# Inputs of a two-layer MoE decoder step stored in the order in which the chip holds them

## The chip, the core and the metric

The kernel runs on one core of a Trainium2 chip. The metric is the device time of one execution in microseconds, as the median of several runs. The arrays are written to the chip's memory (HBM) before the launch, and the host's work on them isn't part of the time. TensorE (PE) multiplies matrices into PSUM; VectorE (DVE), ScalarE (ACT) and GpSimd (POOL) work on data in SBUF, which has 128 partitions; 16 DMA engines move data between HBM and SBUF, fed by queues that SyncE (SP), ScalarE and GpSimd issue to.

## The reference, cut to what matters

520 tokens (512 of a prompt, 8 of a batch that decodes) of 1024 features go through two layers. Everything is float32.

```python
# layer one: gated short convolution
gb, gc, xh = split(x @ a_w_in, 3)               # a_w_in: 1024 x 3072
y = (gb * causal_dwconv(gc * xh, buf, conv_w)) @ a_w_out
# layer two: RG-LRU with a convolution of width 4, then @ b_w_out
# after each mixer, and again after each MoE: x = layer_norm(ALPHA * x + y)
# MoE of each layer: 32 experts, top group, top two experts of a token
hmid = silu(xb @ w_gate[e]) * (xb @ w_up[e])    # w_gate, w_up: 1024 x 512
out = hmid @ w_down[e]                          # w_down: 512 x 1024
```

## The kernel before, in words

**Opening.** The tokens come in as rows, 104 tokens to a tile, into `C`; tiles 0, 1 and most of 4 on SP's queue (`prompt_in`, L558), tiles 2 and 3 and the decoding tokens on ACT's. PE first runs 12 products of the identity (`warm`, L764), then turns each tile by 8 transposes (`first_turn`, `turn_tile`, L756), and DVE and ACT copy the turned tiles into `xT`, which holds features by partition (L1559, L1315). 67 rows of parameters and states come in through ACT's queue in 13 transfers (`rows_in`), are turned by PE (L784) and copied to `feat` (L1590).

**Layer one's input product.** `a_w_in` is cut into 8 column tiles c of 3 parts j (the three outputs of the split), 128 columns each. A tile c has one slot of a ring of 10 slots of 16 KB per partition; `input_piece0(c, j, done)` loads one part (512 KB, L542), in runs of 128 floats. Part 1 of tiles 0 and 1 is multiplied plainly, 16 products each (`conv_product`, `product`, L740). The other 11 pairs of parts (`UNITS`) are done by a seven-product scheme of Strassen's kind: DVE makes sums of the tokens (`token_sums`, L1567 to L1570) and of the weights (`weight_sums(u)`, L1582 to L1585), and PE takes seven groups of 4 products for a unit (`fast_part(u, i)`, L799). Group 0 of unit 0 needs no sums; group 1 waits for them. Unit 0 needs parts 2 and 0 of tiles 0 and 1, since the wait on a slot counts its transfers. After `weight_sums(0)` DVE goes on to the parameter rows (softplus of lambda, `state_taps`, some 7 us of small operations) and `weight_sums(1)`.

**Experts.** After the output product (L843), the router and the ordering of the tokens, the 32 experts of a layer are run one by one, each on 64 rows: gate and up (`project`, L1107), a turn of the hidden rows (L1131), down (`down`, L1143). For every second expert in the middle PE also chooses the rows itself (L1072, L1083); for the others GpSimd gathers them (L675), two experts ahead. Each expert has three matrices of 2 MB, one slot of the ring each. SP loads them in order (`expert` on SP, L538; those of the last expert in halves, L535 and L536), each as soon as PE has freed its slot (`freed`, `room`). Gate and up are read in runs of 16 KB per partition. Down is read as two runs of 8 KB per partition, one from each half of the matrix.

Of the kernel before, what the change touches and what calls it, by code (L numbers as in the profile page):

```python
# [9 lines left out]
ACT = mybir.ActivationFunctionType  # L10
# [64 lines left out]
FIRST_BANK = (0, 2, 4, 6, 0)  # L75
# [3 lines left out]
FIRST_ORDER = (0, 2, 1, 3, 4)  # L79
# [58 lines left out]
def unit_dmas(pos):  # L138

    if pos < 2:  # L140
        return 2
    if pos - RING in SPLIT:
        return 3 if pos - RING in POS_EXP else 2
    if pos < U_IN[0]:
        return 3
    return 2 if POS_IN[1] <= pos < POS_OUT[1] else 1
# [40 lines left out]
def build(nc, a, outs):  # L187
    y_prompt, y_sample, na_p, na_s, nb_p, nb_s, nh_p, nh_s = outs
    with ExitStack() as ctx:
# [50 lines left out]
        xfull = C[:, 0:NT * D].rearrange("p (i d) -> p i d", i=NT)  # L240
        xtok = C[:TT, 0:NT * D].rearrange("p (i d) -> p i d", i=NT)
        rowt = Bt[:NROW, 0:D]

# [80 lines left out]
        def weight_part(c, j, k):  # L324
            w = ring[:, ring_slot(c), :W3].rearrange("p (k j q) -> p k j q", k=KT, j=3)
            return w[:, k * KH:(k + 1) * KH, j, :]
# [41 lines left out]
        x_in = sems("x_in", NT)  # L368
# [6 lines left out]
        setup_mm = sem("setup_mm")  # L375
        setup_dve = sem("setup_dve")
        setup_act = sem("setup_act")
# [97 lines left out]
        w_in0 = a["a_w_in"][0].rearrange("(k p) (j m q) -> p k j m q", k=KT, j=3, m=KT)  # L475
# [6 lines left out]
        downs = [a["moe_w_down"][l].rearrange("e (h p k) n -> e p h (k n)", h=2, k=2) for l in L]  # L482
# [19 lines left out]
        def _(sp):  # L502
# [5 lines left out]
            def expert(l, pos, e):  # L508
                for u, w in enumerate((gates, ups, downs)):
                    s = ring_slot(pos + u)  # L510
                    if pos + u - RING in SPLIT:
                        half = KT * FE // 2
                        if pos + u - RING in POS_EXP:
                            sp.wait_ge(freed, freed_after(pos + u - RING) - 2)
                            sp.dma_start(ring[:, s, :half // 2], w[l][e][:, :half // 2]).then_inc(loaded[s], 16)
                            sp.wait_ge(freed, freed_after(pos + u - RING) - 1)
                            sp.dma_start(ring[:, s, half // 2:half], w[l][e][:, half // 2:half]).then_inc(loaded[s], 16)
                        else:
                            sp.wait_ge(freed, freed_after(pos + u - RING) - 1)
                            sp.dma_start(ring[:, s, :half], w[l][e][:, :half] if u < 2 else w[l][e][:, 0, :]  # L520
                                         ).then_inc(loaded[s], 16)
                        room(pos + u)
                        sp.dma_start(ring[:, s, half:], w[l][e][:, half:] if u < 2 else w[l][e][:, 1, :]
                                     ).then_inc(loaded[s], 16)
                        continue
                    room(pos + u)
                    if pos + u == POS_EXP[1] + RING - 1:
                        sp.wait_ge(x1_out, 16 * 2 * DEPTH)
                        sp.wait_ge(row_in, 16 * (13 + 3 * DEPTH))
                    out = ring[:, s, :] if u < 2 else ring[:, s, :].rearrange("p (h n) -> p h n", h=2)  # L530
                    if e == END and u > 0:
                        half = KT * FE // 2
                        first, second = ((w[l][e][:, :half], w[l][e][:, half:]) if u == 1
                                         else (w[l][e][:, 0, :], w[l][e][:, 1, :]))
                        sp.dma_start(ring[:, s, :half], first).then_inc((last_up, last_down)[u - 1], 16)  # L535
                        sp.dma_start(ring[:, s, half:], second).then_inc(loaded[s], 16)  # L536
                        continue
                    sp.dma_start(out, w[l][e]).then_inc(loaded[s], 16)  # L538

            def input_piece0(c, j, done):  # L540
                out = ring[:, ring_slot(c), :W3].rearrange("p (k j q) -> p k j q", k=KT, j=3)
                sp.dma_start(out[:, :, j, :], w_in0[:, :, j, c, :]).then_inc(done, 16)  # L542
# [14 lines left out]
            def prompt_in(i):  # L557
                sp.dma_start(xfull[:, i, :], a["x_prompt"][0, i * TT:i * TT + P, :]).then_inc(x_in[i], 16)  # L558

            prompt_in(0)  # L560
            prompt_in(1)
            sp.dma_start(xtok[:LAST, NT - 1, :], a["x_prompt"][0, SEQ - LAST:, :]).then_inc(x_in[NT - 1], 16)
            input_piece0(0, 1, first_in[1])
# [4 lines left out]
            for l in L:  # L568
                if l == 0:
                    for c in range(2, KT):  # L570
                        for j in range(3):
                            input_piece0(c, j, loaded[ring_slot(c)])
# [48 lines left out]
        def _(pool):  # L621
# [41 lines left out]
            for l in L:  # L663
# [4 lines left out]
                pool.wait_ge(row_in, 16 * (13 + 3 * (l + 1)))  # L668
# [67 lines left out]
        def _(pe):  # L736
# [8 lines left out]
            def first_turn(i):  # L745
                pe.wait_ge(x_in[i], 16 if i < NT - 1 else 32)
                if i == NT - 1:
                    pe.wait_ge(setup_dve, 1)
                    pe.wait_ge(setup_act, 1)
                turn_tile(xtok[:, i, :], (FIRST_BANK[i], FIRST_BANK[i] + 1)).then_inc(setup_mm, 1)  # L750

# [14 lines left out]
            def conv_product(c, j, n, hf, first=False):  # L766
# [3 lines left out]
                               lambda k: ring[:, s, (k * 3 + j) * P:(k * 3 + j + 1) * P],  # L770
                               lambda k: xT[:, k, hf * HALF:(hf + 1) * HALF], first=first)

            pe.wait_ge(consts, CONSTS)
            warm(WARM)
            for i in FIRST_ORDER:
                first_turn(i)
            pe.wait_ge(setup_dve, NT)
            pe.wait_ge(setup_act, NT)
            pe.wait_ge(first_in[1], 16)
            conv_product(0, 1, 0, 0)  # L780
            conv_product(0, 1, 0, 1).then_inc(mm_in[0], 1)
            pe.wait_ge(row_in, 16 * 13)
            for r in range(KT):
                mm = pe.transpose(ps[:, 6 + r // 4, (r % 4) * NROW:(r % 4 + 1) * NROW], rowt[:, r * P:(r + 1) * P],  # L784
                                  ident[:NROW, :NROW])
            mm.then_inc(setup_mm, 1)
# [16 lines left out]
            for u, (c, j) in enumerate(UNITS):  # L803
                for n in (c, c + 1):
                    pe.wait_ge(loaded[ring_slot(n)], load_target(n))
                for i in range(7):
                    if i == 1:
                        pe.wait_ge(setup_dve, NT + 3 + u)
# [476 lines left out]
        def _(act):  # L1285
# [9 lines left out]
            def rows_in(r, k, src):  # L1295
                act.dma_start(rowt[r:r + k, :], src).then_inc(row_in, 16)

            for i in (2, 3):
                act.dma_start(xfull[:, i, :], a["x_prompt"][0, i * TT:i * TT + P, :]).then_inc(x_in[i], 16)
            act.dma_start(xtok[LAST:TT, NT - 1, :], a["x_sample"][:, 0, :]).then_inc(x_in[NT - 1], 16)  # L1300
            rows_in(R_SA, DEC * 2, a["state_conv_a"][0].rearrange("b w d -> (b w) d"))
            rows_in(R_WA, WA, a["a_conv_w"][0])
            rows_in(R_SB, DEC * 3, a["state_conv_b"][0].rearrange("b w d -> (b w) d"))
            rows_in(R_H, DEC, a["state_h"][0])
            rows_in(R_WB, WB, a["b_conv_w"][0])
            for r, name in ((R_BB, "b_conv_b"), (R_GA, "b_gate_a_b"), (R_GX, "b_gate_x_b"), (R_LAM, "b_lambda")):
                rows_in(r, 1, a[name])
            rows_in(R_G1, DEPTH, a["ln1_g"])
            rows_in(R_B1, DEPTH, a["ln1_b"])
            rows_in(R_G2, DEPTH, a["ln2_g"])  # L1310
            rows_in(R_B2, DEPTH, a["ln2_b"])

            for n_, i in enumerate(FIRST_ORDER):
                act.wait_ge(setup_mm, n_ + 1)
                act.activation(xT[:, 4:8, i * TT:(i + 1) * TT],  # L1315
                               ps[:, FIRST_BANK[i] + 1, :4 * TT].rearrange("p (k t) -> p k t", k=4),
                               ACT.Copy).then_inc(setup_act, 1)
# [222 lines left out]
        def _(dve):  # L1540
# [16 lines left out]
            for n_, i in enumerate(FIRST_ORDER):  # L1557
                dve.wait_ge(setup_mm, n_ + 1)
                dve.tensor_copy(xT[:, 0:4, i * TT:(i + 1) * TT],  # L1559
                                ps[:, FIRST_BANK[i], :4 * TT].rearrange("p (k t) -> p k t", k=4)).then_inc(setup_dve, 1)  # L1560
            def token_sums():
                dve.wait_ge(setup_dve, NT)
                dve.wait_ge(setup_act, NT)
# [9 lines left out]
            def weight_sums(u):  # L1573
# [3 lines left out]
                if u >= 2:  # L1577
# [11 lines left out]
            dve.wait_ge(setup_mm, NT + 1)  # L1589
            dve.tensor_copy(feat[:, :, :].rearrange("p (a c) r -> p a (c r)", a=2), ps[:, 6:8, :4 * NROW]  # L1590
                            ).then_inc(setup_dve, 1)
            dve.wait_ge(setup_dve, NT + 3)

# [145 lines left out]
            for l in L:  # L1741
# [373 lines left out]
                for e in range(END):  # L2115
# [13 lines left out]
                    if e == SPREAD + 1:  # L2129
                        dve.wait_ge(bc_ok, 4 * (l + 1))  # L2130
                        dve.wait_ge(x1_out, 16 * 2 * (l + 1))
                        dve.wait_ge(row_in, 16 * (13 + 3 * (l + 1)))
# [83 lines left out]

# [15 lines left out]
```

## Time and profile before

| what | value |
|---|---|
| median of 3 runs | 1406.62 us (1405.63 to 1407.18) |
| the profiled execution, its own time | 1409.14 us |
| its span in the trace | 1407.4 us |
| PE busy | 1346.2 us, 96% of the span |
| DVE busy | 546.6 us, 39% |
| moved by DMA | 472.88 MB, mean 336 GB/s |

The span is what the trace covers; the execution's own time is 1.74 us longer. A line of the trace such as L740 is a line of the kernel before. One float32 matmul shows as two instructions, so "x32" is 16 products. A share of DMA is that of the 16 engines together.

### The profile page before, as it was taken

The numbers are of one execution on the slowest core, as the hardware profiler recorded it, in microseconds if no ns is written. First come the engines' busy times: TensorE is split into PE (matmuls) and PEld (weight loads), VectorE is DVE, ScalarE is ACT, GpSimd is POOL, SyncE is SP. The second block draws the span as 40 slices with busy tenths as digits, with TensorE's granted clock in tenths as the row PEclk, the third lists the DMA queues.
The fourth block names the chain that finished last, engine by engine and source line by source line (L and its number), as shares of the span: only waits on it lengthen the run. The fifth ranks groups of instructions, "written<-read, shape, count | busy, mean of one in ns | idle before, by whom it ended". The sixth has DMA issues, their size and how long they took to land.

```text
span 1407.4 us, 20418 instructions
## 1 busy us (share of the span) xinstructions
PE 1346.2 (96%) x8720; PEld 898.0 (64%) x8720; DVE 546.6 (39%) x1163; ACT 220.0 (16%) x388; POOL 122.2 (9%) x138
## 2 busy tenths in 40 slices
PE   7999999999999999998899999999999999999886
PEld 6888876565555555664478888666555555566452
DVE  5667676322111121232255888652211111213117
ACT  1000014000101000100134444220000001010012
POOL 0000000101100010111010000010001100112100
PEclk9999999999999999999999999999999999999999
DMA  9930178999999999999994113689999999999995
GB/s 265 299 128 1 52 307 336 386 423 427 424 422 425 425 424 421 426 423 422 382 322 153 60 61 120 273 352 425 424 425 422 424 426 424 425 423 423 421 404 215
DMA packets 98892, 472.88 MB, mean 336 GB/s; under 512 B 16669, under 2 KB 51485, under 8 KB 64233
## 3 DMA queue, kind: packets, MB, share of 16 engines
q1 hardware_dynamic: 82797, 449.74, 79.0%
q0 software_dynamic: 11520, 15.52, 3.2%
q10 hardware_dynamic: 4484, 6.30, 1.6%
q8 instruction: 70, 1.15, 0.3%
q14 instruction: 21, 0.17, 0.0%
HBM read 468.77 MB, written 27.32 MB: 352 GB/s over the span
## 4 chain that ended last, share of the span: by engine, by line
PE 82%; DMA 13%; ACT 2%; DVE 2%; issue 1%; SPq 0%; POOL 0%; POOLq 0%; DVEq 0%
PE ps L1107 26%; PE ps L1143 14%; PE ps L799 10%; PE ps L740 9%; PE ps L843 7%; PE ps L1072 7%; DMA ring<-in_moe_w_down 3%; DMA ring<-in_moe_w_up 3%; DMA ring<-in_moe_w_gate 3%; PE ps L1060 3%; DMA yrows<-A,Bt 1%; PE ps L1083 1%; DMA ring<-in_a_w_in 1%; PE ps L1131 1%; PE ps L860 1%
## 5 line engine op out<-in xcount | busy, mean ns | idle before, releaser
L1107 PE MATMUL ps<-ring,A 128*64 128x256 f32 x4096 | 457.0, 380 | 20.1 <-DMA ring<-in_moe_w_up 8.6
L1107 PEld LDWEIGHTS ps<-ring,A 128*64 128x64 f32 x4096 | 324.7, 137 | 163.0 <-issue 43.4
L1143 PE MATMUL ps<-ring,A 128*64 128x512 f32 x1024 | 233.8, 597 | 8.1 <-DMA ring<-in_moe_w_down 1.5
L2077 DVE TENSOR_TENSOR A<-A,ps 128x256 f32<-128x256 f32 x64 | 26.9, 421 | 547.8 <-PE ps L1107 547.8
L1143 PEld LDWEIGHTS ps<-ring,A 128*64 128x64 f32 x1024 | 75.9, 136 | 120.5 <-issue 113.0
L740 PE MATMUL ps<-A,ring 128*128 128x260 f32 x576 | 130.6, 388 | 3.6 <-DMA ring<-in_a_w_in 3.6
L740 PEld LDWEIGHTS ps<-A,ring 128*128 128x128 f32 x576 | 111.2, 193 | 21.2 <-issue 3.8
L675 POOL DMA_INDIRECT A<-x,idx x42 | 44.5, 1060 | 678.7 <-PE ps L1060 628.9
L1072 PE MATMUL ps<-C,Bt 104*64 104x512 f32 x400 | 95.6, 620 | 0.0
L2080 DVE COPY A<-ps 128x256 f32<-128x256 f32 x64 | 27.1, 424 | 120.6 <-PE ps L1131 120.6
L1480 ACT ACTIVATE A<-ps 128x512 f32<-128x512 f32 x42 | 25.1, 597 | 307.2 <-PE ps L1143 307.2
L1072 PEld LDWEIGHTS ps<-C,Bt 104*64 104x64 f32 x400 | 34.1, 135 | 47.8 <-issue 46.1
L799 PE MATMUL ps<-A,ring 128*128 128x260 f32 x264 | 61.6, 382 | 0.0
L843 PE MATMUL ps<-ring 128*128 128x260 f32 x256 | 58.0, 385 | 0.0
L1060 PE MATMUL ps<-ident,A 128*128 128x128 f32 x336 | 55.2, 288 | 1.2 <-DMA A<-x,idx 1.2
L1060 PEld LDWEIGHTS ps<-ident,A 128*128 128x128 f32 x336 | 44.3, 195 | 18.3 <-issue 18.3
L1467 ACT ACTIVATE A<-ps 128x256 f32<-128x256 f32 x64 | 24.5, 383 | 200.2 <-PE ps L1107 198.0
L799 PEld LDWEIGHTS ps<-A,ring 128*128 128x128 f32 x264 | 50.2, 190 | 7.7
L843 PEld LDWEIGHTS ps<-ring 128*128 128x128 f32 x256 | 48.1, 190 | 9.6 <-issue 2.5
L682 POOL DMA_INDIRECT yrows<-A,Bt x42 | 44.3, 1055 | 91.6 <-ACT A L1480 83.6
L843 PE MATMUL ps<-Bt,ring 128*128 128x260 f32 x192 | 44.3, 386 | 0.0
L843 PEld LDWEIGHTS ps<-Bt,ring 128*128 128x128 f32 x192 | 36.0, 190 | 7.7 <-issue 2.5
(300 smaller groups left out, 1160.2 us busy)
## 6 DMA issues: line engine op xcount, KB each, us to landing
ring<-in_moe_w_gate SPq DMA_DIRECT2D x62, 2048.0 KB, 25.9
ring<-in_moe_w_up SPq DMA_DIRECT2D x60, 2048.0 KB, 25.7
ring<-in_moe_w_down SPq DMA_DIRECT2D x60, 2048.0 KB, 29.0
ring<-in_a_w_in SPq DMA_DIRECT2D x24, 512.0 KB, 7.6
ring<-yrows SPq DMA_DIRECT2D x10, 1024.0 KB, 9.1
ring<-in_moe_w_down SPq DMA_DIRECT2D x8, 1024.0 KB, 35.8
ring<-in_b_w_in SPq DMA_DIRECT2D x8, 1024.0 KB, 12.8
ring<-in_moe_w_up SPq DMA_DIRECT2D x6, 1024.0 KB, 37.7
```

Source lines behind the costliest of these rows:

```text
L675: pool.indirect_dma_start(out=xg[e % IN_BUFS], out_offset=None, in_=x1_dram[l], in_offset=bass.IndirectOffsetOnAxis(ap=idx[:, e:e + 1], ax ...
L682: pool.indirect_dma_start(out=half_rows, out_offset=bass.IndirectOffsetOnAxis(ap=where, axis=0), in_=rows, in_offset=None, bounds_check=2 ...
L740: mm = pe.matmul(bank, lhs(k), rhs(k), start=(k == 0), stop=(k == KT - 1))
L799: mm = pe.matmul(ps[:, part_bank(u, i), :HALF], w[:, k, :], x[i][:, k, :] if i in x else pieces[4 * t[i] + k], start=(k == 0), stop=(k == ...
L843: mm = pe.matmul(ps[:, out_bank(l, g), :HALF], w[:, k, :], x(k), start=(k == 0), stop=(k == KH - 1))
L1060: mm = pe.transpose(ps[:, k // 4, (k % 4) * P:(k % 4 + 1) * P], xv[:, k, :], ident[:, :])
L1072: mm = pe.matmul(ps[h * ROWS:(h + 1) * ROWS, 7, :], slots1[:, i, :], xv[:, h], start=(i == 0), stop=(i == NT - 1))
L1107: mm = pe.matmul(ps[hf * ROWS:(hf + 1) * ROWS, (GATE_BANK, 3)[u], :FH], xgT[:, k, :], ring[:, slot, col:col + FH], start=(k == 0), stop=(k ...
L1143: mm = pe.matmul(ps[nh * ROWS:(nh + 1) * ROWS, 2, :], hidT[:, at:at + ROWS], ring[:, slot, m * D + nh * 512:m * D + (nh + 1) * 512], start ...
L1480: act.activation(yo[j], ps[:, 2, :], ACT.Copy).then_inc(y_act[l], 1)
L2077: tt(gated, gated, ps[:, 3, :FH], ALU.mult).then_inc(ready, 1)
L2080: dve.tensor_copy(hidT, ps[:, 4, :FT * ROWS]).then_inc(ready, 1)
```

## The change

The host lays some inputs out anew before the launch, and the kernel reads them so:

- Tokens: stored by features, as two halves of 4 feature tiles, and loaded straight into `A` (`xT`), 8320 bytes per partition and half. The transposes, their copies and the tile loads are gone.
- Parameter rows: stored by features, loaded straight into `feat` by one transfer; its transposes and copy are gone.
- `a_w_in`: stored by tile c, partition, part j; a part is a run of 4 KB per partition, and tiles 2 to 7 come in one transfer each (12 KB per partition). In the ring the order is part, feature tile, column.
- `w_down`: stored so that the two runs of a partition lie side by side, 16 KB.
- The first part, the second half of the tokens and the parameters are issued by ACT; the first half of the tokens and the other parts by SP.
- PE warms up with 6 products in place of 12, and takes the first part's product in two halves of the features, each behind its half of the tokens.

```diff
 def unit_dmas(pos):
...
-    if pos < U_IN[0]:
-        return 3
...
         def weight_part(c, j, k):
-            w = ring[:, ring_slot(c), :W3].rearrange("p (k j q) -> p k j q", k=KT, j=3)
-            return w[:, k * KH:(k + 1) * KH, j, :]
+            w = ring[:, ring_slot(c), :W3].rearrange("p (j k q) -> p j k q", k=KT, j=3)
+            return w[:, j, k * KH:(k + 1) * KH, :]
...
-        w_in0 = a["a_w_in"][0].rearrange("(k p) (j m q) -> p k j m q", k=KT, j=3, m=KT)
+        w_in0 = a["a_w_in"].rearrange("m p j k q -> m p j (k q)")
+        x_cols = a["x_cols"].rearrange("h p k t -> h p (k t)")
...
-        downs = [a["moe_w_down"][l].rearrange("e (h p k) n -> e p h (k n)", h=2, k=2) for l in L]
+        downs = [a["moe_w_down"][l].rearrange("e p h k n -> e p h (k n)") for l in L]
...
-                    sp.dma_start(out, w[l][e]).then_inc(loaded[s], 16)
+                    whole = w[l][e] if u < 2 else w[l][e].rearrange("p h n -> p (h n)")
+                    sp.dma_start(out, whole).then_inc(loaded[s], 16)
 
             def input_piece0(c, j, done):
-                out = ring[:, ring_slot(c), :W3].rearrange("p (k j q) -> p k j q", k=KT, j=3)
-                sp.dma_start(out[:, :, j, :], w_in0[:, :, j, c, :]).then_inc(done, 16)
+                sp.dma_start(ring[:, ring_slot(c), j * KT * P:(j + 1) * KT * P], w_in0[c, :, j, :]).then_inc(done, 16)
...
-            prompt_in(0)
-            prompt_in(1)
-            sp.dma_start(xtok[:LAST, NT - 1, :], a["x_prompt"][0, SEQ - LAST:, :]).then_inc(x_in[NT - 1], 16)
-            input_piece0(0, 1, first_in[1])
+            sp.dma_start(A[:, :KH * T], x_cols[0]).then_inc(x_in[0], 16)
             input_piece0(1, 1, first_in[0])
...
                     for c in range(2, KT):
-                        for j in range(3):
-                            input_piece0(c, j, loaded[ring_slot(c)])
+                        sp.dma_start(ring[:, ring_slot(c), :W3], w_in0[c].rearrange("p j n -> p (j n)")
+                                     ).then_inc(loaded[ring_slot(c)], 16)
...
-            warm(WARM)
-            for i in FIRST_ORDER:
-                first_turn(i)
-            pe.wait_ge(setup_dve, NT)
-            pe.wait_ge(setup_act, NT)
+            warm(FIRST_WARM)
             pe.wait_ge(first_in[1], 16)
-            conv_product(0, 1, 0, 0)
-            conv_product(0, 1, 0, 1).then_inc(mm_in[0], 1)
-            pe.wait_ge(row_in, 16 * 13)
-            for r in range(KT):
-                mm = pe.transpose(ps[:, 6 + r // 4, (r % 4) * NROW:(r % 4 + 1) * NROW], rowt[:, r * P:(r + 1) * P],
-                                  ident[:NROW, :NROW])
-            mm.then_inc(setup_mm, 1)
+            for part in range(2):
+                pe.wait_ge(x_in[part], 16)
+                for hf in range(2):
+                    mm = conv_product(0, 1, 0, hf, range(part * KH, (part + 1) * KH))
+            mm.then_inc(mm_in[0], 1)
             pe.wait_ge(first_in[0], 16)
...
-            for i in (2, 3):
-                act.dma_start(xfull[:, i, :], a["x_prompt"][0, i * TT:i * TT + P, :]).then_inc(x_in[i], 16)
...
+            act.dma_start(ring[:, ring_slot(0), KT * P:2 * KT * P], w_in0[0, :, 1, :]).then_inc(first_in[1], 16)
+            act.dma_start(A[:, KH * T:], x_cols[1]).then_inc(x_in[1], 16)
+            act.dma_start(feat[:, :, :], a["feat_cols"]).then_inc(row_in, 16)
...
             def token_sums():
-                dve.wait_ge(setup_dve, NT)
-                dve.wait_ge(setup_act, NT)
+                for part in range(2):
+                    dve.wait_ge(x_in[part], 16)
...
-            dve.wait_ge(setup_mm, NT + 1)
-            dve.tensor_copy(feat[:, :, :].rearrange("p (a c) r -> p a (c r)", a=2), ps[:, 6:8, :4 * NROW]
-                            ).then_inc(setup_dve, 1)
-            dve.wait_ge(setup_dve, NT + 3)
...
+            dve.wait_ge(row_in, 16 * ROW_IN)
...
+def laid_out(np, inputs):
...
+    a["x_cols"] = x.T.reshape(2, KH, P, T).transpose(0, 2, 1, 3)
...
+    a["feat_cols"] = np.concatenate(rows).reshape(NROW, KT, P).transpose(2, 1, 0)
+    a["a_w_in"] = a["a_w_in"][0].reshape(KT, P, 3, KT, P).transpose(3, 1, 2, 0, 4)
+    down = a["moe_w_down"].reshape(DEPTH, NE, 2, P, 2, D)
+    a["moe_w_down"] = down.transpose(0, 1, 3, 2, 4, 5)
+    return {name: np.ascontiguousarray(x) for name, x in a.items()}
```

## Rows read from the trace of the kernel before

**Rows 1.** The page: DMA share in tenths, and GB/s, by slice of 35 us.
```profile
DMA  9930178999999999999994113689999999999995
GB/s 265 299 128 1 52 307 336 386 423 427 424 422 425 425 424 421 426 423 422 382 322 153 60 61 120 273 352 425 424 425 422 424 426 424 425 423 423 421 404 215
```

**Rows 2.** The chain that ended last, 0 to 330: start us, us, what.
```profile
0.79 0.41 SPq L558
...
2.19 14.74 DMA ring<-in_a_w_in
...
27.09 0.50 PE ps L784 x8
27.59 7.07 PE ps L740 x32
34.66 135.01 PE ps L799 x616
```

**Rows 3.** Timeline, 0 to 60: start us, us, engine, line, what.
```profile
4.17 5.25 PE L764 MATMUL ps<-ident 128*128 128x128 f32 x24 [4.17 <-POOL rev L658]
...
14.13 0.43 DVE L1567 TENSOR_TENSOR C<-A 128x260 f32<-128x260 f32 x1
...
17.07 10.03 PE L740 MATMUL ps<-A,ring 128*128 128x260 f32 x32 [3.60 <-DMA ring<-in_a_w_in]
...
25.45 0.69 DVE L1582 TENSOR_TENSOR ring<-ring 128x512 f32<-128x512 f32 x1 [4.82 <-DMA ring<-in_a_w_in]
...
27.63 0.69 DVE L1585 TENSOR_TENSOR ring<-ring 128x512 f32<-128x512 f32 x1
...
35.50 0.69 DVE L1582 TENSOR_TENSOR ring<-ring 128x512 f32<-128x512 f32 x1
```

**Rows 4.** Windows of 1 us: busy by engine, granted clock, DMA share, GB/s.
```profile
16.00:17.00 1.00, 0.00 (x0) 0.00 (x0) 0.93 (x3) 0.00 (x0) 0.00 (x0) 0.50 1.13 271
...
22.00:23.00 1.00, 1.00 (x5) 0.84 (x4) 0.00 (x0) 0.00 (x0) 0.00 (x0) 0.66 0.95 279
```

**Rows 5.** DMA queues, 3 to 8: packets, MB, share of 16 engines.
```profile
q1 hardware_dynamic: 278, 1.01, 51.2%
q10 hardware_dynamic: 261, 0.96, 48.9%
```

**Rows 6.** DMA issues of the whole span: KB each, us from issue to landing.
```profile
ring<-in_a_w_out SPq DMA_DIRECT2D x2, 2048.0 KB, 7.9
```

**Rows 7.** DMA queue in 172.5-180.5, 182-185.5, 187.5-196 and 197.5-200.5.
```profile
q1 hardware_dynamic: 224, 3.41, 100.2%
...
q1 hardware_dynamic: 183, 1.47, 99.4%
...
q1 hardware_dynamic: 240, 3.67, 101.1%
...
q1 hardware_dynamic: 154, 1.26, 101.5%
```

**Rows 8.** Expert transfers issued in 290 to 330, then 400 to 440.
```profile
DMA to landing us min/median/max: 12.5/16.1/17.7
...
DMA to landing us min/median/max: 21.7/23.4/25.9
```

**Rows 9.** Waits of PE, 600 to 690: total us, times, longest.
```profile
PE ps L1107 <- DMA ring<-in_moe_w_up: 4.1, 3, 1.5
PE ps L1107 <- DMA ring<-in_moe_w_gate: 3.7, 3, 1.3
PE ps L1143 <- DMA ring<-in_moe_w_down: 1.1, 1, 1.1
```

**Rows 10.** Waits of PE, 1300 to 1408: total us, times, longest.
```profile
PE ps L1107 <- DMA ring<-in_moe_w_up: 4.5, 3, 1.5
PE ps L1107 <- DMA ring<-in_moe_w_gate: 4.1, 4, 1.3
...
PE ps L1143 <- DMA ring<-in_moe_w_down: 0.4, 1, 0.4
```

More of the change, by code:

```diff
@@ L74 @@
 SUMS, TURN_END, SPREAD = 3, 4, 22
-FIRST_BANK = (0, 2, 4, 6, 0)
 SUM_BANK = (5, 0)
@@ L78 @@
 TURN_BANKS = ((4, 7), (2, 3))
-FIRST_ORDER = (0, 2, 1, 3, 4)
+FIRST_WARM = 6
+ROW_IN = 1
 WARM = 12
@@ L238, in build @@
         hT = Bt[:, :].rearrange("p (k t) -> p k t", k=KT)
-        xfull = C[:, 0:NT * D].rearrange("p (i d) -> p i d", i=NT)
-        xtok = C[:TT, 0:NT * D].rearrange("p (i d) -> p i d", i=NT)
-        rowt = Bt[:NROW, 0:D]
         tmp = [C[:, i * T:(i + 1) * T] for i in range(9)]
@@ L365, in build @@
         yo = [A[:, 3 * D + KT * ROWS:4 * D], Bt[:, 7 * 512:8 * 512], A[:, 2 * D + 512:3 * D]]
-        x_in = sems("x_in", NT)
+        x_in = sems("x_in", 2)
         row_in = sem("row_in")
@@ L374, in build @@
         act_c = sem("act_c")
-        setup_mm = sem("setup_mm")
         setup_dve = sem("setup_dve")
-        setup_act = sem("setup_act")
         loaded = sems("loaded", RING)
@@ L528, in expert @@
                         sp.wait_ge(x1_out, 16 * 2 * DEPTH)
-                        sp.wait_ge(row_in, 16 * (13 + 3 * DEPTH))
-                    out = ring[:, s, :] if u < 2 else ring[:, s, :].rearrange("p (h n) -> p h n", h=2)
+                        sp.wait_ge(row_in, 16 * (ROW_IN + 3 * DEPTH))
+                    out = ring[:, s, :]
                     if e == END and u > 0:
@@ L555, in input_unit1 @@
                     sp.dma_start(out[:, :, j, :], w_in1[:, :, j, m, :]).then_inc(loaded[ring_slot(pos)], 16)
-            def prompt_in(i):
-                sp.dma_start(xfull[:, i, :], a["x_prompt"][0, i * TT:i * TT + P, :]).then_inc(x_in[i], 16)
-            prompt_in(0)
-            prompt_in(1)
-            sp.dma_start(xtok[:LAST, NT - 1, :], a["x_prompt"][0, SEQ - LAST:, :]).then_inc(x_in[NT - 1], 16)
-            input_piece0(0, 1, first_in[1])
+            sp.dma_start(A[:, :KH * T], x_cols[0]).then_inc(x_in[0], 16)
             input_piece0(1, 1, first_in[0])
@@ L667, in _ @@
                 pool.wait_ge(x1_out, 16 * 2 * (l + 1))
-                pool.wait_ge(row_in, 16 * (13 + 3 * (l + 1)))
+                pool.wait_ge(row_in, 16 * (ROW_IN + 3 * (l + 1)))
                 pool.wait_ge(turned1, NT * (l + 1))
@@ L743, in product @@
                 return mm
[L745 to L750, printed above, removed]
             def turn_tile(x, banks):
@@ L764, in warm, with conv_product @@
                     pe.matmul(ps[:, bank, :P], ident[:, :], ident[:, :], start=True, stop=True)
-            def conv_product(c, j, n, hf, first=False):
+            def conv_product(c, j, n, hf, ks=range(KT)):
                 s = ring_slot(c)
                 return product(ps[:, 2 * (n % 4) + hf, :HALF],
-                               lambda k: ring[:, s, (k * 3 + j) * P:(k * 3 + j + 1) * P],
-                               lambda k: xT[:, k, hf * HALF:(hf + 1) * HALF], first=first)
+                               lambda k: ring[:, s, (j * KT + k) * P:(j * KT + k + 1) * P],
+                               lambda k: xT[:, k, hf * HALF:(hf + 1) * HALF], ks=ks)
             pe.wait_ge(consts, CONSTS)
-            warm(WARM)
-            for i in FIRST_ORDER:
-                first_turn(i)
-            pe.wait_ge(setup_dve, NT)
-            pe.wait_ge(setup_act, NT)
-            pe.wait_ge(first_in[1], 16)
-            conv_product(0, 1, 0, 0)
-            conv_product(0, 1, 0, 1).then_inc(mm_in[0], 1)
-            pe.wait_ge(row_in, 16 * 13)
-            for r in range(KT):
-                mm = pe.transpose(ps[:, 6 + r // 4, (r % 4) * NROW:(r % 4 + 1) * NROW], rowt[:, r * P:(r + 1) * P],
-                                  ident[:NROW, :NROW])
-            mm.then_inc(setup_mm, 1)
+            warm(FIRST_WARM)
+            pe.wait_ge(first_in[1], 16)
+            for part in range(2):
[3 more added lines that the diff above has]
+            mm.then_inc(mm_in[0], 1)
             pe.wait_ge(first_in[0], 16)
@@ L807, in _ @@
                     if i == 1:
-                        pe.wait_ge(setup_dve, NT + 3 + u)
+                        pe.wait_ge(setup_dve, 2 + u)
                     if u == 0:
@@ L1292, in step @@
                 act.wait_ge(act_c, n[0])
-            def rows_in(r, k, src):
-                act.dma_start(rowt[r:r + k, :], src).then_inc(row_in, 16)
-            for i in (2, 3):
-                act.dma_start(xfull[:, i, :], a["x_prompt"][0, i * TT:i * TT + P, :]).then_inc(x_in[i], 16)
[L1300 to L1317, printed above, removed]
+            act.dma_start(ring[:, ring_slot(0), KT * P:2 * KT * P], w_in0[0, :, 1, :]).then_inc(first_in[1], 16)
+            act.dma_start(A[:, KH * T:], x_cols[1]).then_inc(x_in[1], 16)
+            act.dma_start(feat[:, :, :], a["feat_cols"]).then_inc(row_in, 16)
             act.wait_ge(lam_ok, 1)
@@ L1556, in _ @@
                 dve.memset(dest_base[nh * ROWS:(nh + 1) * ROWS, :], float(NODEST + nh)).then_inc(consts, 1)
[L1557 to L1560, printed above, removed]
             def token_sums():
-                dve.wait_ge(setup_dve, NT)
-                dve.wait_ge(setup_act, NT)
+                for part in range(2):
+                    dve.wait_ge(x_in[part], 16)
                 for k in range(KH):
@@ L2131, in _ @@
                         dve.wait_ge(x1_out, 16 * 2 * (l + 1))
-                        dve.wait_ge(row_in, 16 * (13 + 3 * (l + 1)))
+                        dve.wait_ge(row_in, 16 * (ROW_IN + 3 * (l + 1)))
                     if SPREAD < e <= SPREAD + NT:
@@ L2214 @@
          (1, DEC, WB - 1, D), (1, 1, D), (1, DEC, D)]
+def laid_out(np, inputs):
+    a = {name: np.asarray(x) for name, x in inputs.items()}
+    x = np.concatenate([a.pop("x_prompt")[0], a.pop("x_sample")[:, 0]])
+    a["x_cols"] = x.T.reshape(2, KH, P, T).transpose(0, 2, 1, 3)
+    rows = [a["state_conv_a"][0].reshape(-1, D), a.pop("a_conv_w")[0], a["state_conv_b"][0].reshape(-1, D),
+            a.pop("state_h")[0], a.pop("b_conv_w")[0], a.pop("b_conv_b"), a.pop("b_gate_a_b"), a.pop("b_gate_x_b"),
+            a.pop("b_lambda"), a["ln1_g"], a["ln1_b"], a.pop("ln2_g"), a.pop("ln2_b")]
+    a["feat_cols"] = np.concatenate(rows).reshape(NROW, KT, P).transpose(2, 1, 0)
[3 more added lines that the diff above has]
+    return {name: np.ascontiguousarray(x) for name, x in a.items()}
 def kernel(**inputs):
@@ L2223 @@
     arrays, args = {}, {}
-    for name in inputs:
-        x = np.ascontiguousarray(inputs[name])
+    for name, x in laid_out(np, inputs).items():
         arrays[f"in_{name}"] = x
```

## The prediction

> **What bounds the kernel now.** I read the page first, then the chain of waits, then DMA by stretch. PE is busy for 96% of the span, but that is a mean over stages. The DMA slices show two kinds of stage: 0 to 70 us, where DMA is full at only 265 to 299 GB/s, and the two runs of experts, where it is full at 424 [rows 1]. The chain shows the opening: from 2.19 to 16.93 nothing but the first part of `a_w_in` in flight, then the first product at 17.07 (10.03 us [rows 3]), the turned parameter rows (0.50), the second product (7.07), and from 34.66 on `fast_part` for 135 us without a gap [rows 2]. So the opening is bound by arrival of data, and all that follows, to the end of the output product, by PE.
>
> In the experts PE looks full too. But there the landing of an expert's matrix grows from 16.1 us to 23.4 within 110 us [rows 8]: transfers queue up, since DMA brings them more slowly than PE frees slots. At the end of the layer PE has used up the ring and waits: 4.1 + 3.7 + 1.1 = 8.9 us in layer one, 4.5 + 4.1 + 0.4 = 9.0 in layer two [rows 9, 10]. These layers therefore end when the stream of weights ends, and the sum of the stalls, 17.9 us, is the most that a faster stream can give.
>
> **The opening, part by part.** Before PE's first product two things must be there now: the first part (ACT's queue, 0.52 MB) and the first half of the tokens (SP's, 1.065 MB), 1.59 MB in all, since the two queues share the engines: from 3 to 8 us each had half, 51.2% and 48.9%, and together they moved 1.97 MB in 5 us, 394 GB/s, in packets of 4 KB [rows 5]. The new packets are 4 and 8 KB. 1.59 / 0.394 = 4.0 us. To that comes what a transfer costs beside its bytes: 2 MB of `a_w_out` took 7.9 us [rows 6], of which 2.097 MB at 426 GB/s (below) are 4.9, so 3.0. SP issues first at 0.79 us [rows 2]. Data at 0.8 + 3.0 + 4.0 = 7.8 us. With 426 GB/s it is 7.5, with the 299 of the 512-byte packets [rows 1] 9.1.
>
> The Trainium skill (DMA: Bandwidth & Descriptors, "Anatomy of one DMA") fits a transfer as about 2.0 us plus its bytes at 436 GB/s. By that the data is there at 0.8 + 2.0 + 3.6 = 6.4 us and the gain below is 1.4 us more; the landing in [rows 6] speaks for 3.0.
>
> The first product is 16 products. They took 10.03 us where the second 16 took 7.07 [rows 2, 3]: PE had stood idle for 3.60 us [rows 3], the granted clock was 0.50 (1.2 GHz) at 16 us, and it rose to 2.4 GHz between 22 and 23 us, 5 to 6 us into the work [rows 4]. The new opening has no such pause before the product, but PE has done less: the 12 warming products took 5.25 us [rows 3], 0.44 each for 128 columns, which against 7.07 / 16 = 0.44 for 260 columns is the lower level; six take 2.6, from 4.2 to 6.8, and a pause of 1.0 us follows. I cannot tell when the clock rises. The bounds are 7.07 us (2.4 GHz throughout) and twice that, 14.1. I take the measured 10.0. Its second half needs the second half of the tokens: another 1.59 MB (1.065 of tokens beside 0.52 of weights), so 11.8 us, while the first eight products take at least 3.5 us (to 11.3); at the price taken, no wait.
>
> The transposes of the parameter rows, 0.50 us between the two products, are gone. So unit 0 starts at 7.8 + 10.0 + 7.1 = 24.9 us, where it was 34.66: **9.8 us**. Bounds: 7.5 + 7.1 + 7.1 = 21.7 (13.0 gained) and 9.1 + 14.1 + 7.1 = 30.3 (4.4 gained).
>
> **What could be late in its place.** Unit 0 needs four more parts: with tokens, the other parts and `feat`, 5.55 MB, at 394 GB/s there at 0.8 + 3.0 + 14.1 = 17.9. DVE's 16 token sums (0.43 each [rows 3], 6.9 us) start at 11.8 and end at 18.7; `weight_sums(0)` (25.45 to 27.63 + 0.69, so 2.9 us [rows 3]) ends at 21.6. Group 1 of unit 0 wants them at 24.9 + 1.75 = 26.6. 5.0 us are left, and they go only if the 5.55 MB move at under 279 GB/s. Behind it DVE has the parameters and `weight_sums(1)`, which in [rows 3] ends at 35.50 + 2.9, 10 us after the end of `weight_sums(0)`, so at 32; unit 1 asks for that at 24.9 + 12.3 + 1.75 = 39. The waits of ACT and DVE in this stretch are on each other and on PE, and move with them. Costed at nothing, therefore: the transposes and copies of tokens (they lay ahead of the wait for weights), the copy to `feat`, the other order of the weights in the ring (the same elements per instruction), and the transfers of tiles 2 to 7: 14.9 MB in all at 394 are there by 42 us, and tile 2 is first asked for at 24.9 + 24.5 = 49. On SP the transfers behind them (`a_w_out`, the zeroing of rows) come earlier and are asked for from 160 us on. Expert transfers wait for `freed`, which counts PE's products of the output product, so the whole stream moves with PE.
>
> **The down matrices.** The first six expert transfers ran alone, gate, up, down, twice. Stretches with packets of 16 KB only: 3.41 MB in 8 us at a share of 1.002 and 3.67 in 8.5 at 1.011, which is 425 and 427 GB/s at full share. With 8 KB: 1.47 in 3.5 at 0.994 and 1.26 in 3 at 1.015, 423 and 414 [rows 7]. By the sums, 426 against 418.5: a matrix of 2.097 MB takes 4.92 us in runs of 16 KB and 5.01 in runs of 8 KB, 0.09 less. Three of the 32 lie in the ring before the experts start, and the DMA engines are full from there on; 2 x 29 x 0.09 = **5.3 us**, 2.6 in each layer, less than the 8.9 that stand to be saved. The closest and the farthest pairs of stretches (423 against 425, 414 against 427) give 2.0 and 9.2 us.
>
> The Trainium skill (the same page, "Why small descriptors are slow") has a fixed cost of about 3 cycles a packet. Over 256 and 512 beats that is 0.6% between 8 and 16 KB, 0.03 us a matrix, 1.7 us in all. The rows show more, 1.8%, and the sum goes by them. The page's line that 512 bytes are enough for line rate isn't borne out: 299 against 424 GB/s [rows 1].
>
> **The sum.** 9.8 + 5.3 = 15.1 us. The profiled execution took 1409.1 (span 1407.4); it would take 1394.0, with a span of 1392.3. The median of the runs is 2.5 us below it, 1406.6, so I predict **1391.5 us**.
>
> **Rivals.** (1) *The down runs give nothing*, because 8 KB packets are hidden by the engines' overlap; the 423 of one stretch speaks for it, the 414 of the other against. 9.8 us, 1396.8. (2) *The opening's gain is given back*: something not timed by PE sets the start of the experts. Against: PE is without a gap from 34.66 to the output product, and DMA is idle in slices 4 and 5 [rows 1]. Then only 5.3, 1401.3. (3) *The stream gains enough to end all stalls*: 9.8 + 17.9 = 27.7, 1378.9; it needs down matrices 6% faster (17.9 / 58 = 0.31 us), far above any stretch. (4) *Slower*: the joined down transfers, now one run per partition and the whole matrix in one piece of memory, are read more slowly than in two halves. Gate and up are read in such runs at 426, which speaks against. It decides from 5.01 + 9.8 / 58 = 5.18 us a matrix, 405 GB/s; at 394, the rate of [rows 5], a matrix takes 5.32 and the kernel 58 x 0.31 - 9.8 = 8.2 us more, 1414.8. (5) The change could also fail to show in the opening, if the new loads came at 100 GB/s; nothing near that is seen for such packets, and it is counted in (4).
>
> **Chances.** Forecast 74%, (1) 12%, (2) 6%, (3) 3%, (4) and (5) 5%. From the bounds, 1384.4 to 1400.2; the range that leaves out no more than 2 in 10 is 1386 to 1399. A change under 0.2% (2.8 us) can't be told from none here. Faster 0.93, same 0.02 (between (2) and (4)), slower 0.05.
>
> **What the profile after would show.** The first product of L740's kind at 7.5 to 9 us, taking 7 to 14; `fast_part` from 25; no gap of PE before the output product; DMA at about 390 GB/s in the first 40 us and empty from there; in the experts 426 in place of 424, and stalls on weights at the end of each layer of 6 us in place of 9. I would be wrong if PE started on time but ran its first two products at 1.2 GHz, if unit 0 waited for DVE, or if the gap between packets of 8 and 16 KB in six transfers isn't that of the long stream.

## The result and the profile after

The changed kernel took 1399.98 us in the median of 8 runs (1398.46 to 1403.92), the kernel before 1406.72 in the runs beside it. The ratio is 0.9950, with an interval of 0.9939 to 0.9961: 6.7 us faster, where 15.1 were forecast, and just outside the range. The profiled execution took 1400.29 us, with a span of 1398.5.

The page of the changed kernel, DMA share and GB/s by slice of 35 us, for [rows 1]:

```profile
DMA  9800269999999999999993113799999999999995
GB/s 390 295 1 0 94 278 357 409 426 426 426 427 425 427 426 424 426 424 426 390 318 114 61 60 121 277 365 424 427 426 425 425 428 426 427 426 424 425 404 216
```

DMA runs at 390 GB/s in the first slice (265 before), is done earlier, and in the experts moves about 426 in place of 424, as forecast. It isn't empty from 40 us on, though: `a_w_out` and the zeroing of rows follow the tiles on SP's queue, and the engines are busy until some 59 us. The chain that ended last shows what the forecast didn't have (start us, us, what), for [rows 2]:

```profile
0.79 6.54 DMA ring<-in_a_w_in
...
7.38 14.60 PE ps L727 x64
...
21.99 0.40 ACT C L1285
...
22.42 0.60 ACTq L484
...
23.05 16.30 ACTq L1290
...
41.30 0.40 ACT C L1296
41.70 0.02 issue
41.72 0.44 DVE C L1607
42.16 0.14 issue
42.29 122.82 PE ps L773 x552
165.11 22.79 PE ps L817 x104
```

(L727 is the plain product, L740 before; L773 is `fast_part`, L799 before; L817 the output product, L843 before.) The first product starts at 7.38, and both products take 14.60 together, so `fast_part` is ready to start at 22.0, 12.7 us earlier than in [rows 2]. Then the chain leaves PE for ACT, and stays for 16.30 us in one instruction that computes nothing: the issue of a DMA of 4 KB (L1290, the first of four loads of gain and shift vectors into `gb`). Behind it on ACT's queue stands the copy of unit 0's first group (L1296); DVE's sums of that unit wait for the copy (L1607), and PE's unit 1 for the banks that they free. The waits of PE from 0 to 170 us (total, times, longest):

```profile
PE ps L773 <- DVE C L1607: 6.3, 1, 6.3
PE ps L744 <- POOL rev L645: 4.2, 1, 4.2
PE ps L727 <- DMA ring<-in_a_w_in: 0.3, 1, 0.3
```

And the gap cost more than itself. Windows of 1 us (PE, PEld, DVE, ACT and POOL busy, granted clock, DMA share, GB/s):

```profile
40.00:41.00 1.00, 0.00 (x0) 0.00 (x0) 0.00 (x0) 0.00 (x0) 0.00 (x0) 0.50 1.10 353
...
44.00:45.00 1.00, 1.00 (x3) 0.73 (x3) 0.90 (x4) 0.00 (x0) 0.00 (x0) 0.50 1.13 344
45.00:46.00 1.00, 1.00 (x5) 0.82 (x4) 0.96 (x3) 0.00 (x0) 0.00 (x0) 0.73 0.91 317
46.00:47.00 1.00, 1.00 (x6) 0.88 (x5) 0.96 (x3) 0.00 (x0) 0.00 (x0) 1.00 0.88 302
```

PE came back at 1.2 GHz and did 3 instructions a microsecond in place of 6 until 45 to 46 us. The kernel before started its output product here, in its chain:

```profile
169.67 22.79 PE ps L843 x104
```

so of the 12.7 us only 169.67 - 165.11 = 4.6 were left. 6.3 went into the gap. The other 1.8 went into the lower clock: the 552 instructions behind the gap took 122.82 us, where 552 of the 616 that took 135.01 before are 121.0.

### The profile page after: what moved, and what is told of

The parts are those of the page before. It is cut to its first block, busy times and chain, and to the rows that moved or that the text cites. A ratio compares the mean times of both kernels' runs of the same rounds, so it can differ in the third digit from the quotient of the medians.

```text
span 1398.5 us, 20258 instructions
## 1 busy us (share of the span) xinstructions
PE 1339.6 (96%) x8660; PEld 892.2 (64%) x8660; DVE 542.7 (39%) x1157; ACT 217.6 (16%) x383; POOL 122.6 (9%) x138
## 4 chain that ended last, share of the span: by engine, by line
PE 86%; DMA 9%; ACT 1%; ACTq 1%; DVE 1%; issue 1%; POOL 0%; SPq 0%; POOLq 0%
PE ps L1081 28%; PE ps L1117 15%; PE ps L727 9%; PE ps L773 9%; PE ps L817 7%; PE ps L1046 7%; DMA ring<-in_moe_w_down 3%; DMA ring<-in_moe_w_up 3%; PE ps L1034 3%; PE ps L1219 1%; DMA ring<-yrows 1%; ACTq L1290 1%; PE ps L1105 1%; PE ps L1057 1%; PE ps L834 1%; DMA yrows<-A,Bt 1%
## 5 line engine op out<-in xcount | busy, mean ns | idle before, releaser
L1081 PEld LDWEIGHTS ps<-ring,A 128*64 128x64 f32 x4096 | 325.3, 137 | 158.2 <-issue 39.4
L727 PE MATMUL ps<-A,ring 128*128 128x260 f32 x576 | 128.0, 383 | 0.3 <-DMA ring<-in_a_w_in 0.3
L727 PEld LDWEIGHTS ps<-A,ring 128*128 128x128 f32 x576 | 109.4, 190 | 17.4 <-DMA ring<-in_a_w_in 0.6
L773 PE MATMUL ps<-A,ring 128*128 128x260 f32 x264 | 61.6, 382 | 0.0
L817 PE MATMUL ps<-ring 128*128 128x260 f32 x256 | 58.0, 385 | 0.0
L773 PEld LDWEIGHTS ps<-A,ring 128*128 128x128 f32 x264 | 50.2, 190 | 7.7
L817 PEld LDWEIGHTS ps<-ring 128*128 128x128 f32 x256 | 48.1, 190 | 9.6 <-issue 2.5
L817 PE MATMUL ps<-Bt,ring 128*128 128x260 f32 x192 | 44.3, 386 | 0.0
L1607 DVE TENSOR_TENSOR C<-C,ps 128x260 f32<-128x260 f32 x61 | 25.9, 424 | 42.0 <-PE ps L773 29.0
```

The lines of the kernel that those rows point to most:

```text
L727: mm = pe.matmul(bank, lhs(k), rhs(k), start=(k == 0), stop=(k == KT - 1))
L773: mm = pe.matmul(ps[:, part_bank(u, i), :HALF], w[:, k, :], x[i][:, k, :] if i in x else pieces[4 * t[i] + k], start=(k == 0), stop=(k == ...
L817: mm = pe.matmul(ps[:, out_bank(l, g), :HALF], w[:, k, :], x(k), start=(k == 0), stop=(k == KH - 1))
L1081: mm = pe.matmul(ps[hf * ROWS:(hf + 1) * ROWS, (GATE_BANK, 3)[u], :FH], xgT[:, k, :], ring[:, slot, col:col + FH], start=(k == 0), stop=(k ...
L1607: tt(dst, x, y_, ALU.add).then_inc(ev_b[0], 1)
```

## Where ACT stood, and the experiments

The time that ACT spends in this one issue is called its stall below. The same issue took 3.64 us in the kernel before. ACT's issues there (start us, us):

```profile
35.14 0.60 ACTq L491 DMA_DIRECT2D wr<-in_moe_w_expert  x1
35.77 3.64 ACTq L1336 DMA_DIRECT2D gb<-in_ln_g  x1
39.44 0.46 ACTq L1336 DMA_DIRECT2D gb<-in_ln_b  x1
```

Two loads of router weights are issued ahead of it, by their shape 1024 packets of 16 bytes and 1024 of 128 bytes. In the changed kernel SP's stream of large packets runs beside them. Its DMA queues from 34 to 39 us (q1 is SP's, q10 ACT's; packets, MB, share):

```profile
q1 hardware_dynamic: 289, 1.99, 96.4%
q10 hardware_dynamic: 289, 0.00, 3.3%
```

289 packets of one queue and 289 of the other: here the engines take one of each in turn, though their sizes differ so much. A packet of ACT's that moves a few bytes waits for one of SP's, of 7 KB on average. From 26 us, when ACT's packets get going, to the end of the stall it is 645 and 645. The Trainium skill has this rule (DMA: Bandwidth & Descriptors, "Queues, rings and completion order", at Arbitration: each engine takes a packet of each queue in turn); its packet is a group of descriptors, and in this stretch of the trace it is one for one. It isn't so everywhere. In the kernel before, beside packets of 512 bytes, ACT's queue got ahead while it stalled (37.5 to 39.4 us):

```profile
q10 hardware_dynamic: 1707, 0.11, 76.3%
q1 hardware_dynamic: 446, 0.22, 57.7%
```

**Theory A**: ACT's stall costs the missing 8 us. **Theory B**: they are lost in the experts or at the ends of layers. In A, three forms: A1, the stall is set by the turn-taking with SP's packets; A2, by the engines being full; A3, only what is issued behind the 2048 router packets stalls.

**e1, the small loads later.** The changed kernel, with

```diff
-                if c == 1:
-                    router_weights(act, 0)
...
                 act.activation(tmp[5][:, (u % 2) * HALF:(u % 2 + 1) * HALF], ps[:, part_bank(u, 0), :HALF], ACT.Copy
                                ).then_inc(ev_a[0], 1)
+                if u == 7:
+                    router_weights(act, 0)
+                    for l in L:
+                        for j, name in enumerate(("ln1_g", "ln1_b")):
...
```

> The changed kernel with ACT's six small loads (router weights and the four gain and shift vectors) issued after the copy of unit 7 in place of after the second plain product. Theory A (ACT stood in the issue of a small load for 16.3 us, so its copy for unit 0 came late and PE stood for 6.3 us and then ran at 1.2 GHz for some us): no gap of PE between 7.4 us and the output product, which starts at 157 us in place of 165.1; the kernel is 8 us faster than the changed one, about 14.5 below the kernel before, ratio 0.990. Theory B (the missing microseconds are lost in the experts and at the layers' ends): the output product still starts at 165, ratio 0.995.

Measured: 1392.6 us, ratio 0.9897 (0.9882 to 0.9911). Its chain:

```profile
21.80 135.01 PE ps L773 x616
156.80 22.79 PE ps L817 x104
```

No gap, and the output product 8.3 us earlier than in the changed kernel; theory A holds. The two first traces speak against B too: behind the start of the output product the changed kernel gains another 4.3 us (4.6 us ahead there, 8.9 in the span). e1's issues, at a time when no other queue is active:

```profile
109.93 0.60 ACTq L484 DMA_DIRECT2D wr<-in_moe_w_expert  x1
110.56 0.60 ACTq L1296 DMA_DIRECT2D gb<-in_ln_g  x1
```

**e2, smaller packets in the stream.** The changed kernel, with

```diff
                     for c in range(2, KT):
-                        sp.dma_start(ring[:, ring_slot(c), :W3], w_in0[c].rearrange("p j n -> p (j n)")
-                                     ).then_inc(loaded[ring_slot(c)], 16)
+                        for j in range(3):
+                            input_piece0(c, j, loaded[ring_slot(c)])
```

> The changed kernel with tiles 2 to 7 loaded in three parts each, so in packets of 4 KB in place of 12 KB; the small loads stay where they are. Theory A1 (a DMA engine takes a packet of each queue in turn, so each small packet of ACT's waits for one of SP's, 0.16 us in place of 0.46): the long issue takes 5 to 7 us in place of 16.3, PE has no gap or under 1 us, ratio 0.990. Theory A2 (the small loads wait because the engines are full, whatever the packets' size): the issue stays at 13 to 17 us and the ratio at 0.995.

Measured: 1393.67 us, ratio 0.9900 (0.9886 to 0.9915). The issue and the two queues during the stall (23.2 to 33.1 us):

```profile
23.22 9.92 ACTq L1292 DMA_DIRECT2D gb<-in_ln_g  x1
```

```profile
q1 hardware_dynamic: 1062, 3.85, 99.2%
q10 hardware_dynamic: 767, 0.01, 4.7%
```

and PE waited for DVE 1.0 us in place of 6.3:

```profile
PE ps L775 <- DVE C L1609: 1.0, 1, 1.0
```

The engines are as full as in the changed kernel (99.2%), so A2 falls. The stall lies between the 5 to 7 us of A1 and the 13 to 17 of A2. The same issue thus took 0.60 us with no stream beside it, 3.64 with packets of 512 bytes, 9.92 with packets of 3.6 KB on average (3.85 MB / 1062), and 16.30 with 8.8 KB on average in the changed kernel (6.68 MB / 761). It grows with the size of the stream's packets, as A1 says, but less than in proportion. Part of that is a start that both share: ACT's packets hardly move before 26 us in either kernel. From there to the end of the stall the changed kernel moved 645 of them in 13.35 us, 20.7 ns each, beside packets of 8.4 KB, and e2 751 in 7.14 us, 9.5 ns each, beside 3.6 KB: 2.2 times the time for 2.3 times the size. How many of ACT's packets must move before the issue is taken isn't a fixed number (657 in the changed kernel, 767 in e2, 784 by 111.16 us in e1, where no stream slowed them, 1790 in the kernel before), and stays open.

**e3, the same move in the kernel before.** The six loads behind unit 7, the rest as before.

> The kernel before with the same six small loads moved behind unit 7's copy. Theory A: nothing, since PE had no gap there: ratio 1.000 within 0.002, the first output product at 169.7 us as before. Rival: the small loads also cost the kernel before, by slowing the loads beside them; then it starts the output product earlier.

Measured: 1407.73 us, ratio 0.9995 (0.9984 to 1.0006), with the output product from 170.01. Nothing, as theory A says: there ACT's 3.64 us were covered.

**e5, the other order.** The changed kernel, the loads at the same place in time:

```diff
                 if c == 1:
-                    router_weights(act, 0)
                     for l in L:
                         for j, name in enumerate(("ln1_g", "ln1_b")):
...
+                    router_weights(act, 0)
```

> The changed kernel with the order of ACT's six small loads turned round, at the same place in time: the four of gain and shift (128 packets each, as counted from their size) first, the two of router weights (1024 packets each) behind them. Theory A3 (ACT's queue takes some 2,000 packets that aren't yet moved, and an issue beyond that stands until the engines have taken some; the first gain load was the one beyond): no issue above 1 us except perhaps the last one, a few us, and PE has no gap; ratio 0.990, as with the loads moved. Rival (a load of the gain form is slow to issue while the stream runs): the first gain load stands for 16 us again, ratio 0.995.

Measured: 1391.39 us, ratio 0.9891 (0.9872 to 0.9909). ACT's last three issues:

```profile
24.14 0.45 ACTq L1289 DMA_DIRECT2D gb<-in_ln_b  x1
24.62 0.46 ACTq L484 DMA_DIRECT2D wr<-in_moe_w_group  x1
25.11 1.22 ACTq L484 DMA_DIRECT2D wr<-in_moe_w_expert  x1
```

The gain loads take 0.34 to 0.45 us beside the running stream, and PE has no gap (`fast_part` from 22.76, output product from 157.77). So it isn't the form of these loads, and it isn't that an issue is slow while the stream runs: it is being behind the two router loads. One line in another place is worth as much as moving all six loads.

**e4, the down matrices alone.** The kernel before, with

```diff
-        downs = [a["moe_w_down"][l].rearrange("e (h p k) n -> e p h (k n)", h=2, k=2) for l in L]
+        downs = [a["moe_w_down"][l].rearrange("e p h k n -> e p h (k n)") for l in L]
```

and the whole transfers read as one run.

> The kernel before with the down matrices alone laid out in 16 KB runs. My term: 0.09 us for each of 58 matrices, 5.3 us, ratio 0.9962; stalls on weights of about 6 us at each layer's end in place of 9. Rival 1: packets of 8 KB cost nothing in the long stream: ratio 1.000. The page's 3 cycles a packet: 1.7 us, ratio 0.9988.

Measured: 1403.69 us, ratio 0.9975 (0.9964 to 0.9986): 3.5 us, between 2.0 and 5.1. No gain at all lies well outside; my 5.3 and the 1.7 of the fixed cost a packet lie outside by 0.2 to 0.3 us only. The trace of e4 also had 1.1 us of luck ahead of the output product (168.54 against 169.67), in a product that this change doesn't touch: 8.94 us against 10.03. The long stream is a closer measure. SP's queue from 300 to 600 us in the kernel before, and then in the changed one:

```profile
q1 hardware_dynamic: 10936, 122.57, 96.7%
```

```profile
q1 hardware_dynamic: 8450, 123.06, 96.5%
```

It moves 0.40% more in the same time. In all nine traces, here and in the same stretch of layer two (970 to 1270 us), it is 122.38 to 122.65 MB with runs of 8 KB and 122.93 to 123.16 with 16 KB. Over two streams of some 412 us, 0.40% is 3.3 us.

**e6, the opening alone.** e1 with the down matrices as in the kernel before.

> The changed kernel with the small loads moved behind unit 7 and the down matrices as in the kernel before, two runs of 8 KB. What is left is the new opening alone. If the down runs give 3 to 3.5 us (0.4% of bytes per time in two streams of 412 us), this is slower than the moved version by that: ratio 0.992. If they give my 5.3 us: 0.9935. If the opening and the downs overlap in what they save: 0.990. The output product starts at 157 us.

Measured: 1396.43 us, ratio 0.9919 (0.9900 to 0.9937), 11.4 us; the output product from 157.14. That is 12.5 us earlier than in the kernel before; the interval, 8.9 to 14.1, holds it. With e1 (0.9897) it leaves 0.0022 for the downs, 3.1 us, which the two intervals alone can't tell from nothing. SP's queue there, 300 to 600 us, is back at the amount before:

```profile
q1 hardware_dynamic: 10956, 122.38, 96.6%
```

**e7, no warming.** e1 without `warm(FIRST_WARM)`.

> The moved version without the six warming products. If they are what brought PE to 2.4 GHz by the time of the first product (14.6 us for the two, 7.3 each), the first product now takes about 10 us, as in the kernel before, and unit 0 starts 2.5 to 3 us later, at 24.5 us: ratio 0.9915. If the clock rises at the same time without them: no difference, 0.990.

Measured: 1392.56 us, ratio 0.9891 (0.9870 to 0.9912). Its chain, and that of e5, which warms with six:

```profile
7.50 16.01 PE ps L727 x64
23.52 135.01 PE ps L772 x616
```

```profile
7.59 15.17 PE ps L727 x64
22.76 135.01 PE ps L773 x616
```

The two products take 16.0 us without warming, and 14.3 to 15.2 with it (14.60 in the changed kernel, 14.27 in e6). So the six products are worth 0.8 to 1.7 us of the opening, less than the 2.5 to 3 expected; the times of the runs can't tell that from nothing. The rows show where it comes from (e7, then the changed kernel):

```profile
10.00:11.00 1.00, 1.00 (x4) 0.81 (x3) 0.00 (x0) 0.00 (x0) 0.00 (x0) 1.00 0.94 378
11.00:12.00 1.00, 1.00 (x6) 0.81 (x6) 0.69 (x2) 0.00 (x0) 0.00 (x0) 1.00 1.02 412
```

```profile
8.00:9.00 1.00, 1.00 (x6) 0.88 (x5) 0.00 (x0) 0.00 (x0) 0.00 (x0) 1.00 1.03 435
```

PE does 4 instructions a microsecond until 11 us without warming, and 6 from 8 us on with it. The column of the granted clock reads 1.00 in all three rows, so in these first microseconds the level is read from the rate.

## Why the prediction was wrong, and where it was right

**The step that failed** is the one under "What could be late in its place": "The waits of ACT and DVE in this stretch are on each other and on PE, and move with them." ACT's issues of small loads between its two copies and unit 0's copy are waits on DMA. Before, they ended at 40.9 us, 6.2 after unit 0 began, and unit 1's second group asked for the banks some 14 us after unit 0 began, so they were covered. The change put large packets beside them, and they ended at 41.3, 19.3 us after unit 0 began. The row was in the profile before (3.64 us in the issue of 4 KB, where its neighbours take 0.46), and I left the small loads out of the sum, since their code was unchanged. What they take turns with had changed. This step cost 8.1 us (PE 6.3 of gap, 1.8 of lower clock), shown by e5 and e1, which by their ratios take 15.3 and 14.5 us off the kernel before, near the 15.1 of the sum; the sum's two terms were each off, in opposite directions (below).

**Data at 7.8 us**: the first product starts at 7.38 in the changed kernel, at 7.26 to 7.87 in the others with the new opening. Right. The 6.4 from the fit of the Trainium skill (DMA: Bandwidth & Descriptors, "Anatomy of one DMA") was too early; the page gives that fit for transfers that GpSimd issues, and these were issued by SP and ACT. The queues moved 1.17 and 0.92 MB from 3 to 8 us, 418 GB/s in place of 394.

**First product 10.0, second 7.1**: 14.60 together. Mis-sized by 2.5 us: PE ran at 6 instructions a microsecond, the rate of 2.4 GHz, from 8 us on, so the price lay at the lower end of its bounds. The 10.03 of the row before isn't a fixed price either: the same product, behind pauses of 3.4 to 3.6 us, took 10.25 in e3 and 8.94 in e4. The pause here was at most 0.8.

**Unit 0 at 24.9**: 22.0. DVE had its token sums at 17.7 and the weight sums at 20.5, ahead of the 18.7 and 21.6 reckoned, and PE did not wait for them. The opening term was 12.7, not 9.8, before the stall.

**Down matrices, 5.3 us**: 3.5 (2.0 to 5.1), and 3.3 from the stream. Right in kind, mis-sized. 58 x 0.09 is 5.2, not 5.3, and the larger error is the 0.09: I took the time of packets at full share in a stretch of 8.5 us against 3.5, 1.8% in a third of the bytes, which is 0.6% of the stream. The long stream showed 0.4%; why it is less, no run shows. The stalls at the end of layer one after the change:

```profile
PE ps L1081 <- DMA ring<-in_moe_w_gate: 3.8, 3, 1.3
PE ps L1081 <- DMA ring<-in_moe_w_up: 3.3, 3, 1.3
...
PE ps L1117 <- DMA ring<-in_moe_w_down: 0.4, 1, 0.4
```

7.5 us for the 8.9 of [rows 9], where 6 were expected. The 1.4 us less are near half of the 3.3 that the two streams gained.

**The account.** 12.7 in the opening, 8.1 lost to the stall, 3.3 from the downs leave 7.9 us; the ratio's interval is 5.5 to 8.6 us, its middle 7.0. The remaining microsecond is within it and isn't explained. The two traces lie further apart than the medians, 8.9 us in span: 4.6 at the output product, 6.1 at layer two's first product (720.70 against 714.64), 2.8 more from there to the end.

**The rivals.** None held. (1), down runs that give nothing, and (4), a slower kernel, are excluded by e4. (2), the opening's gain given back, is nearest, but not as it was put: not something downstream that PE doesn't time, but a wait on ACT 20 us later. (3), an end to all stalls, would have needed 6% faster downs; 7.5 us of stalls were left in layer one.

The version that beats both kernels is e5 or e1: 1391.39 and 1392.6 us, ratios 0.9891 and 0.9897, with intervals that overlap.

## What to carry to other kernels

When a change makes the packets of one queue larger, look at every other queue's small transfers that run beside it, and at what their issuing engine has to do next. An issue that takes microseconds in the profile before was here a wait on DMA in an engine's program order; put it where nothing urgent is queued behind it, or issue the loads of many small packets last. And an edit that speeds the opening moves all unchanged work into another neighbourhood: check each unchanged instruction there, not only the changed ones.

## What the runs showed of the hardware

- Beside a stream of large packets two queues were served packet for packet: 645 and 645 in 13.35 us, with sizes of a few bytes and of 8.4 KB on average. Beside packets of 512 bytes they were not: 1707 and 446 in 1.9 us. A 4 KB load issued at 23.05 us held ACT for 16.30 us behind 2048 small packets; without them ahead of it the same form took 0.34 us beside the same stream.
- ACT isn't alone in this, and the number of packets counts, beside the bytes. Late in layer one transfers land 36 to 44 us after their issue in the kernel before, and SP's own issues there take 2.40 to 6.54 us from 615.94 us on. In e4, where the same bytes of the down matrices come in half the packets and nothing else differs, they take 0.33 us until 638.40; in e6, with the down matrices as before, they take 2.13 us and more from 598.67 on, against 635.98 in the changed kernel.
- Packets of 8 KB and 16 KB differ by 1.8% in their own time at full share, but by 0.4% in what a stream with a third of its bytes in them moves: 123.06 MB against 122.57 in 300 us.
